# Layer norm finished in token-major layout and transposed by DMA instead of TensorE

**Profiler page.** The page is one execution under the profiler, slowest core; times in us unless marked ns, Lnnn a source line. Parts: engine busy times, 40 slices in busy tenths (PEclk is TensorE's granted clock), DMA queues, the critical chain, the costliest instruction groups (busy, mean ns, idle before and its releaser), DMA issues.

```text
span 273.8 us, 4615 instructions; the slowest of 8 cores (271.0 to 273.8 us)
## 1 busy us (share of the span) xinstructions
PE 250.6 (92%) x1759; PEld 137.9 (50%) x1786; DVE 176.1 (64%) x288; ACT 152.3 (56%) x271; POOL 54.4 (20%) x105
## 2 busy tenths in 40 slices
PE   4478998798999999999999899999999999999991
PEld 1366448655644454444566554544544554554440
DVE  1642244365499999999985654355665657457883
ACT  2464348859822098753299925835624561562374
POOL 0335623354500000006100002101211120131331
PEclk9999999999999999999999999999999999999998
DMA  6999999400599967546698019341344642455435
GB/s 142 299 336 326 352 307 342 156 1 4 108 134 149 198 161 158 84 116 126 135 166 169 0 25 230 130 156 60 117 132 153 231 153 79 169 215 161 167 153 230
DMA packets 23336, 44.70 MB, mean 163 GB/s; under 512 B 9681, under 2 KB 13521, under 8 KB 23186
## 3 DMA queue, kind: packets, MB, share of 16 engines
q1 hardware_dynamic: 21538, 39.23, 47.3%
q0 software_dynamic: 1488, 4.85, 11.8%
q10 hardware_dynamic: 288, 0.33, 0.3%
HBM read 38.32 MB, written 10.93 MB: 180 GB/s over the span
## 4 chain that ended last, share of the span: by engine, by line
PE 82%; ACT 5%; DMA 5%; issue 2%; DVE 2%; POOL 1%; SPq 1%; ACTq 0%
PE PS L50 82%; DMA XA<-xp 5%; DVE HG L50 2%; ACT HG L50 2%; ACT HT L50 1%; POOL STAT L50 1%; SPq L50 1%; ACT U L50 0%; ACT TH L50 0%; ACT WT L50 0%; ACT XF L50 0%; DVE XR L50 0%; ACT SGP L50 0%; ACT HTH L50 0%; ACT JUNKB L50 0%
## 5 line engine op out<-in xcount | busy, mean ns | idle before, releaser
L50 PE MATMUL PS<-HT,WIN 128*128 128x512 bf16 (+1 forms) x813 | 145.6, 332 | 4.2 <-ACT HT L50 1.8
L50 PEld LDWEIGHTS PS<-HT,WIN 128*128 128x128 bf16 x832 | 70.8, 99 | 67.9 <-ACT HT L50 2.6
L50 ACT ACTIVATE JUNKB<-XR 128x1024 bf16<-128x1024 f32 (+1 forms) x20 | 17.7, 886 | 46.6 <-DVE XR L50 46.6
L50 ACT ACTIVATE WT<-WTAB,PP 128x384 bf16<-128x384 f32 x64 | 33.9, 605 | 4.7 <-DMA WTAB<-wtab 4.7
L50 DVE TENSOR_TENSOR XR<-PS,XR 128x512 f32<-128x512 f32 x32 | 22.0, 688 | 20.5 <-PE PS L50 20.4
L50 PE MATMUL PS<-WOUT,MIXC 128*128 128x512 bf16 x125 | 32.5, 379 | 0.2
L50 PE MATMUL PS<-WOUT,PL 128*128 128x512 bf16 x124 | 32.3, 379 | 0.2
L50 POOL TENSOR_SCALAR STAT<-STAT 128x1 f32<-128x1 f32 (+1 forms) x33 | 10.2, 310 | 105.6 <-ACT JUNKB L50 70.8
L50 DVE SCALAR_TENSOR_TENSOR HG<-XA,STAT,GB 128x1024 bf16<-128x1024 f32 x16 | 21.3, 1331 | 14.4 <-POOL STAT L50 14.3
L50 ACT ACTIVATE HT<-PS 128x1024 bf16<-128x1024 bf16 x16 | 16.3, 1026 | 12.7 <-PE PS L50 12.7
L50 ACT ACTIVATE HG<-XA 128x1024 bf16<-128x1024 f32 x16 | 16.9, 1058 | 8.8 <-DMA XA<-xp 7.0
(11 more groups left out here) (107 smaller groups left out, 258.3 us busy)
## 6 DMA issues: line engine op xcount, KB each, us to landing
XA<-xp SPq DMA_DIRECT2D x16, 512.0 KB, 15.4
XR<-xp SPq DMA_DIRECT2D x16, 512.0 KB, 3.8
STG<-w_in SPq DMA_DIRECT2D x12, 512.0 KB, 15.8
yp<-XR SPq DMA_DIRECT2D x12, 512.0 KB, 2.6
vdram<-VST SPq DMA_DIRECT2D x4, 520.0 KB, 4.6
VS<-vdram SPq DMA_DIRECT2D x4, 520.0 KB, 6.8
WIN<-w_in POOLq DMA_DIRECT2D x2, 1024.0 KB, 17.0
WOUT<-w_out POOLq DMA_DIRECT2D x1, 2048.0 KB, 19.1
```

The lines of the kernel that those rows point to most:

```text
L50: ins = fn(*args, **kw)
```

**Starting point.**

- time, median of 3 (lowest to highest): 275.06 us (274.72 to 276.26)
- profiled execution: 274.89 us, span of its slowest core 273.8 us
- spans of the 8 cores: 271.0 to 273.8 us
- granted TensorE clock, share of full speed: 0.991 to 0.998
- TensorE matmul busy: 250.6 us, 92%
- VectorE busy: 176.1 us, 64%
- ScalarE busy: 152.3 us, 56%
- GpSimd busy: 54.4 us, 20%
- chain that ended last: TensorE 82%, ScalarE 5%, DMA 5%

**Task.**

```python
h = rms_norm(x, norm_g)
u, g_pool, v_a, v_b, g_conv = jnp.split(h @ w_in, ..., axis=-1)   # 512 columns each
pool_out = silu(g_pool) * pooled(u)            # windows, 128x128 mixers, scale
v = v_a * sigmoid(v_b)
c = causal_dwconv(v_ext, dw_w, dw_b)           # 31 taps, each channel alone
c = silu(layer_norm(c, ln_g, ln_b))            # over the 512 channels
c = c @ pw_w + pw_b
conv_out = silu(g_conv) * c
y = x + concat([pool_out, conv_out]) @ w_out
return rms_norm(y, final_g)
```

**Modification.**

- VectorE now finishes the normalization in `CO`, tile by tile, with two passes (`dve_lny`): (x - mean) * gain, then * 1/std + bias. Gain and bias are rows broadcast over the partitions (`LGB`, `LBB`), loaded by two new DMAs.
- ScalarE applies Silu from `CO` into a new bf16 buffer of four slots, `LNB` (`act_lnb`).
- A DMA transpose on SyncE's queue moves each 128x512 tile from `LNB` into `LNOT` (`sp_lt`).
- `pe_lno`, `act_cz` and `act_lno` are gone; the 32 rows of the running streams keep the old way.
- In SyncE's list the loads of `final_g` and of the first six residual tiles now stand behind the first four transposes, and transposes 4 to 7 behind those loads. Tiles of later quads are dealt over the output tiles by `LN_AT` and `LT_AT`.
- The statistics of the first quad are taken ahead of the last gate multiply; `nmr` is no longer computed for the quads.

```diff
+LN_AT = {0: (6, 7), 2: (8, 9), 3: (10, 11), 6: (12, 13), 7: (14, 15)}
+LT_AT = {1: (8, 9), 2: (10, 11), 5: (12, 13), 6: (14, 15)}
...
-        def pe_lno(q):
-            for c in range(4):
-                b = bank(('lt', q, c))
-                for pq in range(4):
-                    pe.wait_ge(cz, 4 * q + pq)
-                    ins = pe.run(nc.tensor.transpose, out=PSB_[b][:, pq * 128:(pq + 1) * 128],
-                                 in_=CO[:, 4 * q + pq, c * 128:(c + 1) * 128], identity=ID32[:])
-                done(ins, ('lt', q, c))
...
-                        pe.wait_ge(lnot, (q, c))
+                        for pq in range(4):
+                            pe.wait_ge(d_lt[pq], 4 * q + pq)
...
             for m in range(3):
                 pe_gc(1, m)
-            pe_lno(0)
             pe_gc(1, 3)
             pe_pw(0)
...
-                if pq == 1 and q < 3:
-                    pe_lno(q + 1)
...
+        def act_lnb(p):
+            act.wait_ge(mixp, gp_order[-1])
+            act.wait_ge(lny, p)
+            if p >= 4:
+                act.wait_ge(d_lt[p % 4], p - 4)
+            lnb.inc(act.run(nc.scalar.activation, out=LNB[:, p % 4, :], in_=CO[:, p, :], func=AF.Silu), p)
...
+            for m in range(3):
                 act_sgc(0, m)
-            for p in range(4):
-                act_cz(p)
+            act_lnb(0)
+            act_sgc(0, 3)
+            act_lnb(1)
+            act_lnb(2)
+            act_sgc(1, 0)
+            act_lnb(3)
+            act_sgc(1, 1)
+            act_sgc(1, 2)
             act_lnz_h()
-            for m in range(3):
-                act_sgc(1, m)
-            act_lno(0)
             act_sgc(1, 3)
-            for p in range(4, 7):
-                act_cz(p)
+            act_lnb(4)
+            act_lnb(5)
...
+                for i in LN_AT.get(p, ()):
+                    act_lnb(i)
...
+        def dve_lny(p):
+            dve.wait_ge(d_lg, 0)
+            dve.wait_ge(mv, p // 4)
+            lnc.inc(dve.run(nc.vector.scalar_tensor_tensor, out=CO[:, p, :], in0=CO[:, p, :], scalar=MV[:, p, 0:1],
+                            in1=LGB[:], op0=ALU.subtract, op1=ALU.mult), p)
+            dve.wait_ge(lnpow, p // 4)
+            dve.wait_ge(d_lb, 0)
+            dve.wait_ge(lnc, p)
+            lny.inc(dve.run(nc.vector.scalar_tensor_tensor, out=CO[:, p, :], in0=CO[:, p, :], scalar=RLN[:, p:p + 1],
+                            in1=LBB[:], op0=ALU.mult, op1=ALU.add), p)
...
             for ch in range(NCHUNK):
                 dve_co(ch)
+                if ch == NCHUNK - 1:
+                    dve_ln_stats(0)
                 dve_mixp(ch % 4, 1 - ch // 4)
-            dve_ln_stats(0)
+            for p in range(4):
+                dve_lny(p)
+            dve_ln_stats(1)
             dve_ln_h()
-            dve_ln_stats(1)
+            dve_lny(4)
+            dve_lny(5)
             dve_mixc(0)
...
+                if q < 2 and pq == 1:
+                    dve_ln_stats(q + 2)
+                for i in LN_AT.get(p, ()):
+                    dve_lny(i)
...
+        def sp_lt(p):
+            if p < 4:
+                sp.wait_ge(mixp, gp_order[-1])
+            else:
+                landed(sp, ('pw', p // 4 - 1, 3))
+            sp.wait_ge(lnb, p)
+            d_lt[p % 4].inc(sp.run(nc.sync.dma_start_transpose, out=LNOT[:, :, p % 4 * 128:p % 4 * 128 + 128],
+                                   in_=LNB[:, p % 4, :]), p)
...
             landed(sp, ('pm', 3, 0))
+            d_lb.inc(sp.run(nc.sync.dma_start, out=LBB[:], in_=rows_d[2:3, :].partition_broadcast(128)), 0)
+            for p in range(4):
+                sp_lt(p)
             d_fg.inc(sp.run(nc.sync.dma_start, out=FGB[:], in_=fg_d.partition_broadcast(128)), 0)
             for p in range(6):
                 sp_xr(p)
+            for p in range(4, 8):
+                sp_lt(p)
             for p in range(NPH - 4):
                 sp_y(p)
                 if p + 6 < NPH:
                     sp_xr(p + 6)
...
+                for i in LT_AT.get(p, ()):
+                    sp_lt(i)
```

More of the change, by code:

```diff
@@ L99, in emit_program @@
     ng_d = din("norm_g", (1, 1024))
-    rows_d = din("rows", (1, 512))
+    rows_d = din("rows", (3, 512))
     wt_d = din("wtab", (NCHUNK, 128, 384))
@@ L129, in emit_program @@
         DWB, z = at(z, "DWB", (128, 512), F32)
+        LGB, z = at(z, "LGB", (128, 512), F32)
         assert z <= z_win + 24 * 1024
@@ L184, in emit_program @@
         LNZH, z = at(z, "LNZH", (32, 512), F32)
+        LNB = at(o - 4096, "LNB", (128, 4, 512), BF16)[0]
         ST, z = at(max(z, z_v + 6144), "ST", (128, 540), F32)
@@ L211, in emit_program @@
         FGB, z = at(z_win + 24576, "FGB", (128, 1024), F32)
+        LBB, z = at(z, "LBB", (128, 512), F32)
         ID32, o = at(o, "ID32", (128, 128), F32)
@@ L258, in emit_program @@
         d_gp, d_gc, d_pmw, d_pww, d_wout = [sig("d_" + n, 16) for n in ("gp", "gc", "pmw", "pww", "wout")]
-        d_cpool, d_cconv, d_dwb, d_fg = [sig("d_" + n, 16) for n in ("cpool", "cconv", "dwb", "fg")]
+        d_cpool, d_cconv, d_dwb, d_lg, d_lb, d_fg = [
+            sig("d_" + n, 16) for n in ("cpool", "cconv", "dwb", "lg", "lb", "fg")]
+        d_lt = [sig("d_lt%d" % s, 16) for s in range(4)]
         d_wtab = [sig("d_wtab%d" % s, 16) for s in range(4)]
@@ L275, in emit_program @@
             sig(n) for n in ("wt", "state", "co", "bns", "mv", "lneps", "lnpow", "nmr")]
-        cz, lnzh, lnot, lnoth, sgc, mixc, mixch = [
-            sig(n) for n in ("cz", "lnzh", "lnot", "lnoth", "sgc", "mixc", "mixch")]
+        lnc, lny, lnb, lnzh, lnoth, sgc, mixc, mixch = [
+            sig(n) for n in ("lnc", "lny", "lnb", "lnzh", "lnoth", "sgc", "mixc", "mixch")]
         xadd, osq, oeps, ors, osum, oscale, yscale, xfin = [
@@ L293, in taken @@
                 return (mixch, key[1]) if key[0] == 'h' else (mixc, key)
-            return {'u': u, 'vb': th, 'va': vst, 'gp': sgp, 'pm': mixp, 'cv': co, 'lt': lnot, 'gc': sgc,
+            return {'u': u, 'vb': th, 'va': vst, 'gp': sgp, 'pm': mixp, 'cv': co, 'gc': sgc,
                     'o': xadd}[kind], key
@@ L736, in act_lnz_h @@
             lnzh.inc(ins, 0)
[L738 to L748, removed]
         def act_lno_h():
@@ L874, in scalar_program @@
                     act_wt(c_, (j,))
-            for m in range(4):
+            for m in range(3):
                 act_sgc(0, m)
-            for p in range(4):
-                act_cz(p)
+            act_lnb(0)
[6 more added lines that the diff above has]
+            act_sgc(1, 2)
             act_lnz_h()
-            for m in range(3):
-                act_sgc(1, m)
-            act_lno(0)
             act_sgc(1, 3)
-            for p in range(4, 7):
-                act_cz(p)
+            act_lnb(4)
+            act_lnb(5)
             for p in range(NPH - 4):
@@ L1099, in dve_ln_stats @@
             dve_ln_eps(q)
-            dve_ln_nmr(q)
         def dve_ln_h():
@@ L1245, in vector_program @@
                     dve_mixc(q + 1)
-                if q < 2 and pq == 1:
-                    dve_ln_stats(q + 2)
                 if p == 7:
@@ L1363, in gpsimd_program @@
             d_wout.inc(pool.run(nc.gpsimd.dma_start, out=WOUT[:], in_=wout_d), 0)
-            for q in (0, 'h', 1):
+            for q in (0, 1, 'h'):
                 pool_ln_pow(q)
@@ L1453, in sync_program @@
             d_dwb.inc(sp.run(nc.sync.dma_start, out=DWB[:], in_=rows_d[0:1, :].partition_broadcast(128)), 0)
+            d_lg.inc(sp.run(nc.sync.dma_start, out=LGB[:], in_=rows_d[1:2, :].partition_broadcast(128)), 0)
             sp_shuffle(3)
@@ L1577 @@
         norm_g=np.ascontiguousarray(np.asarray(inp['norm_g'], np.float32).reshape(1, 1024)),
-        rows=np.ascontiguousarray(np.stack([np.asarray(inp[n][0], np.float32) for n in ('dw_b',)])),
+        rows=np.ascontiguousarray(np.stack([np.asarray(inp[n][0], np.float32) for n in ('dw_b', 'ln_g', 'ln_b')])),
         wtab=_wtab(inp['dw_w'][0]),
```

**After the run.** The edit saved 2.4% of the run time.

The changed kernel takes 268.89 us (median of 4) against 275.66 us for the kernel before (median of 4, run beside it), 6.8 us less. One of the four executions of each kernel fell into a slower state of the chip (308.33 and 322.57 us), and the ratio leaves it out: 0.9755, 95% interval 0.9717 to 0.9794. The other three have medians of 268.66 and 275.06 us, 6.4 us apart.

A forecast was written before the change was run, and what follows sets the result against it. TensorE was taken to bound the stretch from the gates before the first pointwise product to the last output product; 275.1 - 7.0 for transposes removed + 2 for stall = 270 us, range 266.8 to 275.5.

The forecast's parts named there:

- Four quads of transposes make 7.0 us: On TensorE before each next gate: sixteen fp32 transposes hold it 1.75 us, so removing all 64 saves 7.0 us.
- A tile costs VectorE about 1.28 us, 20.5 us in all: On VectorE: two added 512-column passes per tile, priced by the 1276 ns final scaling on 1024 columns, for 16 tiles.
- The first quad is the tight place: Before the first pointwise product: it could start at 175.6, while the fourth Silu ends near 172 and fourth transpose lands at 174.6.
- 2 us of stall there and in the gating that follows: At the first quad and the gating after it: 2 us allowed for stall with several DMA transposes in a queue.
- A 512 KB store lands in 2.6 us: On the DMA path: no row prices a transpose, so a store's 2.6 us serves as bound; the fourth lands at 174.6.
- The way to the other side: SyncE's queue: four transposes at 4 us or more each delay first product to about 185, residual loads late; 278 us, slower 0.22.

**Why the prediction was right.**

The forecast was 270.0 us, faster by about 5 us, and the kernel came to 268.9 us, faster by 6.4 to 6.8. The main cause of the outcome is that 64 fp32 transposes left TensorE's queue, which bounds the run from the gates to the last output product, while all that replaced them ran on engines and queues that never held TensorE back by more than 0.6 us.

- **"Four quads of transposes make 7.0 us."** Right, to the size. From the last mixer product to the last group of output products TensorE took 105.61 us before and 98.6 us after on five of the eight cores: 7.0 us. With 64 idle transposes put back on TensorE, and the new path left as it was, the kernel took 275.18 us, a ratio to the time before of 1.0014 (0.9992 to 1.0037). The price came from the start of one group to the start of what follows (1.75 us for sixteen, 0.11 us each) and not from a transpose's own 273 ns, which would have given 17.5 us (64 x 0.273): transposes overlap in the queue. The same trace shows it: sixteen of them take 1.91 us, not 16 x 0.273 = 4.4.
- **"A tile costs VectorE about 1.28 us, 20.5 us in all."** Too low. The two passes take 0.744 and 0.752 us, 1.50 us a tile and 23.9 us in all. Half of a 1024-column pass (1.276 us) is not the price of a 512-column pass. (VectorE's total rose by 19.8 us only, in part because the `nmr` passes are gone and passes in a row overlap a little.) The error did no harm: the forecast had VectorE's work in the first quads add up to nearly TensorE's own time, and it is at 9.9 of 10 us from 185 to 205, but TensorE is at 10.0 there.
- **"The first quad is the tight place."** Right. The fourth transpose started 3.5 us before the product needed it and landed after 2.5: under 1 us of slack. With the first four transposes doubled, TensorE waited 2.4 to 2.6 us, and the kernel took 271.95 us (ratio to before 0.9912 instead of 0.9755).
- **"2 us of stall there and in the gating that follows."** This is the term that was mis-sized. No row stood behind it: by the forecast's own times the fourth transpose landed at 174.6 and the product could start at 175.6. At the product TensorE waited for nothing on any core; at the gating that follows, two cores waited 0.27 us, and the stretch lost at most 0.56 us. With that instead of 2 us the sum gives 268.1 to 268.7.
- **"A 512 KB store lands in 2.6 us", taken as the bound of a transpose.** It held: the first four transposes took 2.4 to 2.6 us each to land, on every core. That this figure fitted was luck: a store is another kind of transfer, and after the change the stores themselves took 4.8 us. And it held because the change put the residual loads behind the transposes. With final_g and four loads in front they took 2.5 to 9.6 us over the eight cores (4.4 to 8.6 on core 1), and the kernel 273.42 us.
- **The way to the other side, transposes that pass SyncE at 4 us or more.** They pass at 1.27 us each when nothing is in front, so this did not happen. A late first product does cost what the forecast feared, but another cause has to make it late: with all six residual loads ahead of the transposes, in the old order of the queue, two of the loads blocked the queue until TensorE's last gates had ended, TensorE waited 7.5 to 9.1 us and the kernel took 278.82 us, 1.5% slower than before, while the transposes still passed at 1.3 to 1.5 us each. So the same change of layout gains 2.5% or loses 1.5%, by the order of one queue.

The Trainium skill (VectorE: DVE Perf Modes, the section on the three transpose paths) gives 390 ns for a 128x128 bf16 transpose on TensorE and 1309 ns on the DMA path. The trace has 1.27 us of queue and 2.5 us to landing on the DMA path for four times as much, and for fp32 on TensorE 0.273 us for one and 0.11 us a piece in a row. It also shows that the comparison is not what decides: TensorE's 0.11 us a piece lay on the path that sets the end, and the 1.27 us, with 0.8 us to spare at the first quad, did not.

**What to carry to other kernels.**

Price what leaves a full engine by the distance between the starts of its neighbours, not by one instruction's length, and then ask when the first consumer on the new path needs its data: here everything hung on under 1 us at the first quad, and the later quads had room. A transfer on the critical path belongs in front of bulk loads in its queue, both because an issue behind it can block on a late wait and because bulk in flight took its landing here from 2.5 to 6.8 us at the median on one core (3.5 to 7.8 over the eight). When an idle gap of 2.5 us opens on TensorE, count more than the gap: on six of eight cores the clock fell after it.

**What the runs showed of the hardware.**

- A wait of 2.4 to 2.6 us on TensorE, after dense work at a granted clock of 1.00, was followed on six of eight cores by a clock of 0.50 (1.2 GHz); sixteen products took 5.25 to 5.31 us instead of 3.62, so such a gap cost 4.2 to 4.4 us of the stretch to the last output products. Two cores with a gap of the same length kept the full clock. So the length of the gap alone does not tell: with four loads ahead of the transposes a core that waited 2.61 us lost the clock and one that waited 3.26 us kept it; after waits of 7.5 to 9.1 us all eight cores had longer products (4.96 to 6.48 us). The Trainium skill (TensorE: Matmul & The Clock Gate, Part 1) names 1.2 GHz and 2.4 GHz as the two states, and these rows agree.
- With transposes alone in flight (from 170 to 175 us in the run with the first four doubled, core 2) the DMA engines moved 105 GB/s at a share of 0.52. The queue sets that pace, one transpose of 128 KB every 1.31 us; per full share it is an estimated 200 GB/s (105 / 0.52). With loads alone in flight (from 163 to 170 us in the run with all six loads in front) they moved 137 to 285 GB/s at shares of 0.73 to 1.02, an estimated 187 to 283 GB/s per full share over the eight cores. The Trainium skill (Advanced Engine Details and Errata, X-Bar Transpose) says transposes are as fast as regular DMAs; no run here moves the same bytes both ways, and these rows neither confirm nor refute it for 128 KB transposes within SBUF.
- A small load that was issued first is not always spared by the bulk behind it: with 2.5 MB issued right after it the 256 KB bias row took 5.8 to 6.2 us to land on four cores and 3.6 to 4.2 us on the other four, and without 3.3 to 4.1 us on all eight.
